# First layer begun in five parts of columns, each with its part of w_ada, input and queries' weights

### What does this kernel compute?

```python
def trunk_layer(x, ctx, c, c_ctx, p, ang_r, ang_c, need_ctx):
    shift, scale, gate = jnp.split(jax.nn.silu(c) @ p['w_ada'] + p['b_ada'], 3, axis=-1)
    shift_c, scale_c, gate_c = jnp.split(jax.nn.silu(c_ctx) @ p['w_ada'] + p['b_ada'], 3, axis=-1)
    h = x * (1.0 + scale[:, None, :]) + shift[:, None, :]
    hc = ctx * (1.0 + scale_c) + shift_c
    (a_q, ...) = jnp.split(h @ p['w_in'], pts, axis=-1)
    (ca_q, ...) = jnp.split(hc @ p['w_in'], pts, axis=-1)
    ...
```

### What does the change do?

The first pieces of w_ada are cut by columns into five parts: chunks 0, 1, 2-3, 4-5 and 6-7. Each piece holds shift and scale of its chunks. The input turned (xT) and the queries' weights (QW) come from one array, chunk by chunk, behind the piece of the same part. The queries' weights leave the ring. GpSimd takes no part in the first scaled input: ScalarE makes the first 256 tokens of each chunk, VectorE the others. TensorE does the queries of part n-1 around the w_ada products and the turning of part n; one PSUM bank is zeroed instead of two.

```diff
-ADA_FIRST = [(0, 0), (0, 2), (0, 1), (0, 3)]
+ADA_FIRST = [(0, 1), (1, 2), (2, 4), (4, 6), (6, 8)]
-FIRST_PIECES = [x for n in range(2) for x in [(f"a{l}ada{j}", 4096) for l, j in ADA_FIRST[2 * n:2 * n + 2]] + [
-    (f"a0qa{n}", 2048)]]
+FIRST_PIECES = [(f"a0f{n}", 2048 * (b - a)) for n, (a, b) in enumerate(ADA_FIRST)]
...
+        FX = r3(arena[:, ma.at + 5120:ma.at + 5120 + 8192], 8)
+        xT, QW = FX[:, :, 0:512], FX[:, :, 512:1024]
...
             fetch(cc, cT, d_cc)
-            load("a0ada0")
-            fetch(BADA[:, 0:24], pa[0][:, 0:24], d_bada)
-            fetch(cst[:, C_ID:C_MASK], consts[:, C_ID:C_MASK], d_id)
-            load("a0ada2")
-            for n in range(2):
-                x = slice(2048 * n, 2048 * n + 2048)
-                fetch(arena[:, XT0:XT0 + 4096][:, x], xinT[:, x], d_xt[n])
-                load("a0ada3" if n == 0 else "a0qa1")
+            for n, (k0, k1) in enumerate(ADA_FIRST):
+                load(f"a0f{n}")
+                if n == 0:
+                    fetch(BADA[:, 0:24], pa[0][:, 0:24], d_bada)
+                    fetch(cst[:, C_ID:C_MASK], consts[:, C_ID:C_MASK], d_id)
+                fetch(FX[:, k0:k1, :], r3(first, 8)[:, k0:k1, :], d_first[n])
...
-            def q_half(n, t):
-
-                w = use(f"a0qa{n}", 4)
+            def first_queries(n, t):
+
+                p.wait_ge(landed(d_first[n]))
                 b = psum("dense", 0, "q", t) if n else bank("dense", 0, "q", t)
-                for k in range(4):
-                    p.wait_ge(ht_made(0, 4 * n + k, t // 2))
-                    ins = mm(b, hT[:, 4 * n + k, 128 * t:128 * t + 128], w[:, k, :], n + k == 0, n + k == 4)
+                for k in range(*ADA_FIRST[n]):
+                    p.wait_ge(ht_made(0, k, t // 2))
+                    ins = mm(b, hT[:, k, 128 * t:128 * t + 128], QW[:, k, :], k == 0, k == 7)
                 return ins
...
                 if l == 0:
-                    for n in range(2):
-                        ada_products(n, "pf", *ADA_FIRST[n])
-                    for n in range(2):
+                    for n in range(len(ADA_FIRST)):
+                        first = (1, 2)[n == 2]
+                        for t in range(first if n else 0):
+                            first_queries(n - 1, t)
+                        ada_products(n, "pf", f"a0f{n}")
+                        for t in range(first, first + 1 if n else 0):
+                            first_queries(n - 1, t)
                         ada_columns(n, "ps", "pf")
-                    q_half(0, 0)
-                    q_half(0, 1)
-                    ada_products(2, "pf", *ADA_FIRST[2])
-                    q_half(0, 2)
-                    ada_products(3, "pf", *ADA_FIRST[3])
-                    ada_columns(2, "ps", "pf")
-                    q_half(0, 3).then_inc(dn_pe.hit(0, GROUP[0][("qh", 3)]), 1)
-                    ada_columns(3, "ps", "pf")
+                        for t in range(first + 1, 4 if n else 0):
+                            first_queries(n - 1, t)
...
+                    for n, (k0, k1) in enumerate(ADA_FIRST):
+                        ada_rows(n, "pf", 256 * (k1 - k0))
+                        a.wait_ge(landed(d_first[n]), dense_dve(0, "ps", n))
+                        for kk in range(k0, k1):
                             e.activation(hT[:, kk, 0:256], xT[:, kk, 0:256], ACT.Identity, scale=sc3[:, 8 + kk, 1:2],
-                                         bias=sc3[:, kk, 1:2]).then_inc(ht_act.hit(0, kk // 2), 1)
+                                         bias=sc3[:, kk, 1:2]).then_inc(ht_act.hit(0, kk), 1)
...
+            def first_sum(n):
+                k0, k1 = ADA_FIRST[n]
+                k = k1 - k0
+                v.wait_ge(dense_done(0, "ps", n), landed(d_bada, 0), dense_dve(0, "ps", n - 1) if n else None)
+                e.tensor_reduce(AS[:, 0:4 * k].rearrange("p (a b) -> p a b", b=2), psum("dense", 0, "ps", n)[:, 0:256 * k].rearrange(
+                    "p (i g r) -> p i r g", i=2 * k, g=4)[:, :, 0:2, :], AX, ALU.add).then_inc(v.own(), 1)
+                v.wait_ge(v.now())
+                for i in range(2):
+                    ins = stt(r3(SCOL[0], 24)[:, 8 * i + k0:8 * i + k1, :], r3(AS[:, 2 * k * i:2 * k * i + 2 * k], k), float(i),
+                              BADA[:, 8 * i + k0:8 * i + k1].unsqueeze(2).to_broadcast([128, k, 2]), ALU.add, ALU.add)
+                ins.then_inc(dn_dve.hit(0, BY_DVE[0][("ps", n)]), 1)
...
-            for i in range(2):
-                e.memset(ps[i], 0.0).then_inc(pt_zero.hit(0, i), 1)
+            e.memset(ps[0], 0.0).then_inc(pt_zero.hit(0, 0), 1)
```

More of the change, by code:

```diff
@@ L222, in take, with build_program @@
         return self.arena[:, self.at - n:self.at]
-def build_program(nc, wf, consts, cT, xin, xinT, pa, ra, rpost, pb, rfin, out):
+def build_program(nc, wf, consts, cT, xin, first, pa, ra, rpost, pb, rfin, out):
     with ExitStack() as ctx:
@@ L246, in build_program @@
         CX = arena[:, SB - 2048:SB]
-        XT0 = SB - 4096
         PT4 = [X[:, 0:512], X[:, 512:1024]]
@@ L311, in build_program @@
         XR = [mm_.take(1024) for _ in range(2)]
-        xT = r3(arena[:, XT0:XT0 + 4096], 8)
         mw = Mem(arena, mg_at)
@@ L397, in build_program @@
         lane_sem = {x: sem("own_" + x) for x in ("act", "dve", "pool")}
-        d_cc, d_id, d_cst, d_mask, d_fr, d_out = (ev(n, k) for n, k in (
-            ("d_cc", 16), ("d_id", 16), ("d_cst", 16), ("d_mask", 16), ("d_fr", 16), ("d_out", 32)))
+        d_cc, d_id, d_cst = (ev(n, k) for n, k in (("d_cc", 16), ("d_id", 16), ("d_cst", 16)))
         d_bada, d_par, d_row, d_sw, d_bs, d_rp, d_pb = (ev(n, 16, 16) for n in (
             "d_bada", "d_par", "d_row", "d_sw", "d_bs", "d_rp", "d_pb"))
-        d_xt = [ev(f"d_xt{i}", 16) for i in range(2)]
+        d_first = [ev(f"d_first{i}", 16) for i in range(len(ADA_FIRST))]
         d_xr = [ev(f"d_xr{i}", 16, 16) for i in range(2)]
@@ L411, in landed @@
             return e.end(l)
+        d_mask, d_fr, d_out = (after(x, k) for x, k in zip(d_first, (16, 16, 32)))
         cs_tanh, cs_ready = ev("cs_tanh", 1), ev("cs_ready", 1)
-        pt_zero = after(cs_ready, 2)
+        pt_zero = after(cs_ready, 1)
         mg_sum = ev("mg_sum", 54)
@@ L419, in build_program @@
         FLAT = [[g for step in s for g in step if g[0] not in ("hx", "w1", "w2")] for s in DENSE]
-        FIRST = [("pf", 0, "A"), ("pf", 1, "A"), ("ps", 0, "V"), ("ps", 1, "V"), ("pf", 2, "A"), ("pf", 3, "A"),
-                 ("ps", 2, "V"), ("qh", 3, "-"), ("ps", 3, "V")]
+        FIRST = [(g, n, kind) for n in range(len(ADA_FIRST)) for g, kind in (("pf", "A"), ("ps", "V"))]
         FLAT[0] = FIRST + FLAT[0]
@@ L443, in seven_sum @@
             return dense_dve(l, n, "w" + s)
-        ht_act, ht_dve, ht_pool, ht_pe = ev("ht_act", 4, 8), ev("ht_dve", 10, 8), ev("ht_pool", 2), ev("ht_pe", 0, 8)
+        ht_act, ht_dve, ht_pool, ht_pe = ev("ht_act", 8, 8), ev("ht_dve", 8, 8), ev("ht_pool", 0), ev("ht_pe", 0, 8)
         sv_stats, sv_rstd, sv_norm, ys_done = (ev(n, 4, 2) for n in ("sv_stats", "sv_rstd", "sv_norm", "ys_done"))
@@ L701, in piece_done @@
             out = {}
-            for n, (l, j) in enumerate(ADA_FIRST):
-                out[f"a{l}ada{j}"] = dense_done(0, "pf", n)
+            for n in range(len(ADA_FIRST)):
+                out[f"a0f{n}"] = dense_done(0, "pf", n)
             for n, (l, j) in enumerate(ADA_LATER):
@@ L706, in piece_done @@
             for l in range(2):
-                if l == 0:
-                    out["a0qa0"], out["a0qa1"] = dense_done(0, "qh", 3), dense_done(0, "q", 3)
                 out[f"a{l}qa"], out[f"a{l}kv"] = dense_done(l, "q", 3), dense_done(l, "lr", 0)
@@ L763, in build_program @@
         PASS = [[0, 1, 2, 3], [1, 0, 3, 2]]
[L765 to L768, removed]
         def ht_made(l, kk, s):
[L771 to L774, removed]
+            return (ht_dve if s else ht_act).at(l, kk)
         def merge_start(l):
@@ L877, in token, with ada_products @@
                 return ins
-            def ada_products(n, g, l, j):
-                w = use(f"a{l}ada{j}", 8)
-                p.wait_ge(cs_ready.at(0, 0), pt_zero.at(0, n) if g == "pf" and n < 2 else None)
+            def ada_products(n, g, name):
+                w = use(name, 8)
+                p.wait_ge(cs_ready.at(0, 0), pt_zero.at(0, 0))
                 b = bank("dense", 0, g, n)
@@ L884, in ada_products @@
                     r = 32 * (kk % 4)
-                    ins = mm(b[r:r + 2, :], cs3[:, kk, :], w[:, kk, :], kk < 4, kk >= 4)
+                    ins = mm(b[r:r + 2, 0:w.shape[2]], cs3[:, kk, :], w[:, kk, :], kk < 4, kk >= 4)
                 ins.then_inc(dn_pe.hit(0, GROUP[0][(g, n)]), 1)
@@ L890, in ada_columns @@
                 b = bank("dense", 0, g, n)
-                for i in range(4):
+                for i in range(2 * (ADA_FIRST[n][1] - ADA_FIRST[n][0]) if g == "ps" else 4):
```

(66 more changed lines are left out.)

### What did one profiled run look like?

How to read it: one execution, slowest core, us unless ns; L and a number is a source line. 1 busy time by engine, 2 the same in 40 slices (tenths; PEclk the granted TensorE clock), 3 DMA queues, 4 the chain that set the end, 5 groups by cost and what they waited for, 6 DMA issues and landing times.

```text
span 1542.9 us, 20421 instructions
## 1 busy us (share of the span) xinstructions
PE 1491.6 (97%) x8416; PEld 1125.4 (73%) x8416; DVE 754.8 (49%) x1546; ACT 430.0 (28%) x846; POOL 287.9 (19%) x314
## 2 busy tenths in 40 slices
PE   6989999999999999999999999999999999999997
PEld 2578776455788884655968988588888758888873
DVE  1266655552634333532646721375687217568721
ACT  1132354423121220131335430134223213422320
POOL 0234102210566431130112211110100101010010
PEclk9999999999999999999999999999999999999999
DMA  8632224300122213331322253422412342231231
GB/s 367 232 156 110 110 110 164 137 28 17 66 99 108 95 55 113 139 110 55 116 104 110 110 219 127 191 110 110 152 69 110 120 166 110 110 146 75 99 119 41
DMA packets 17376, 184.31 MB, mean 119 GB/s; under 512 B 2306, under 2 KB 2818, under 8 KB 4740
## 3 DMA queue, kind: packets, MB, share of 16 engines
q1 hardware_dynamic: 17284, 183.01, 31.2%
HBM read 181.95 MB, written 1.05 MB: 119 GB/s over the span
## 4 chain that ended last, share of the span: by engine, by line
PE 90%; ACT 3%; issue 2%; DVE 2%; DMA 1%; POOL 1%; SPq 0%; POOLq 0%; ACTq 0%; DVEq 0%
PE ps L850 87%; PE ps L905 3%; DMA arena<-in_wf 1%; POOL arena L2607 1%; ACT arena L1459 1%; DVE arena L1933 1%; ACT L1887 0%; ACT L1885 0%; DVE arena L1927 0%; DVE arena L1930 0%; ACT arena L1755 0%; ACT arena L1885 0%; ACT arena L1771 0%; ACT L1773 0%; ACT L1771 0%
## 5 line engine op out<-in xcount | busy, mean ns | idle before, releaser
L850 PE MATMUL ps<-arena 128*128 128x256 f32 (+9 forms) x7924 | 1441.7, 366 | 36.1 <-DMA arena<-in_wf 13.2
L850 PEld LDWEIGHTS ps<-arena 128*128 128x128 f32 (+6 forms) x7924 | 1072.7, 178 | 374.3 <-issue 235.7
L2607 POOL TENSOR_TENSOR arena<-arena 128x256 f32<-128x256 f32 (+6 forms) x254 | 254.3, 1022 | 822.2 <-DVE arena L1933 392.9
L1933 DVE SCALAR_TENSOR_TENSOR arena<-arena 128x256 f32<-128x256 f32 (+4 forms) x482 | 237.7, 546 | 114.7 <-ACT arena L1653 18.2
L1459 ACT ACTIVATE arena<-ps 128x512 f32<-128x512 f32 (+3 forms) x312 | 149.8, 499 | 481.7 <-PE ps L850 392.7
L1927 DVE TENSOR_TENSOR arena<-arena 128x1024 f32<-128x1024 f32 (+12 forms) x253 | 204.9, 836 | 160.0 <-ACT arena L1459 91.0
L1933 DVE SCALAR_TENSOR_TENSOR arena<-arena,ps 128x256 f32<-128x256 f32 (+2 forms) x109 | 47.5, 445 | 151.9 <-PE ps L850 92.2
L1927 DVE TENSOR_TENSOR arena<-ps,arena 128x512 f32<-128x512 f32 (+16 forms) x141 | 60.0, 450 | 124.1 <-PE ps L850 115.4
L905 PEld LDWEIGHTS ps<-arena 128*128 128x128 f32 x488 | 55.6, 141 | 33.0 <-issue 20.5
L905 PE MATMUL ps<-arena 128*128 128x128 f32 x488 | 72.0, 277 | 6.3 <-DVE arena L1927 2.0
L1930 DVE TENSOR_SCALAR arena<-arena 128x256 f32<-128x256 f32 (+9 forms) x181 | 62.1, 378 | 15.7 <-POOL arena L2607 10.8
(11 more groups left out here) (96 smaller groups left out, 295.6 us busy)
## 6 DMA issues: line engine op xcount, KB each, us to landing
arena<-in_wf SPq DMA_DIRECT2D x69, 2048.0 KB, 8.0
arena<-in_wf SPq DMA_DIRECT2D x22, 1024.0 KB, 7.1
arena<-in_wf SPq DMA_DIRECT2D x2, 1152.0 KB, 7.8
arena<-in_xinT SPq DMA_DIRECT2D x2, 1024.0 KB, 16.0
arena<-in_xin SPq DMA_DIRECT2D x4, 512.0 KB, 3.7
arena<-in_rp SPq DMA_DIRECT2D x2, 1024.0 KB, 8.1
arena<-in_consts SPq DMA_DIRECT2D x1, 1410.0 KB, 19.5
arena<-in_pa SPq DMA_DIRECT2D x2, 532.0 KB, 9.8
```

The costliest lines, as they stand in the source:

```text
L850: return e.matmul(o, l, r, start=start, stop=stop, skip_group_check=True)
L1933: return e.scalar_tensor_tensor(out=o, in0=x, scalar=s, in1=y, op0=op0, op1=op1)
L2607: return e.tensor_tensor(o, x, y, op)
```

### How fast was the old version?

| | |
|---|---|
| time, median of 3 runs | 1541.52 us (1540.02 to 1543.2) |
| profiled execution, span | 1542.9 us |
| PE busy | 1491.6 us, 97% of the span |
| DVE, ACT, POOL busy | 49%, 28%, 19% |
| PEclk in all 40 slices | 9 (90% of full speed or more) |
| HBM traffic | 119 GB/s mean, 367 GB/s in the first slice |
| chain that ended last | PE 90%, ACT 3%, issue 2%, DVE 2%, DMA 1%, POOL 1% |

### Faster or slower?

The kernel needs nearly the same time, 0.26% less.

The changed kernel takes 1537.68 us (median of 10 runs, 1535.16 to 1541.61) beside 1542.44 us (median of 10 runs, 1540.02 to 1546.22) for the kernel before on the same chip. The ratio is 0.9974, 95% interval 0.9963 to 0.9986: 0.26% faster.

The account below looks back on a forecast made before the run. The first 54 us were taken as bound by the first landing, then engine handovers, then TensorE. Queries ending 5.2 us early, less about 1 us for slow products, gave 1541.5 - 4.2 = 1537.3 us, range 1534.8 to 1541.0.

Parts of the forecast that it names:

- The first product starts near 6.7 us instead of 9.19.: Kernel start: a first piece of 1 MB should land near 6.7 us; TensorE's first product started at 9.19 us before.
- Queries of the part before fill the waits.: After part one is turned and scaled, by about 11 us, TensorE always has the previous part's queries to fill waits.
- The weights of parts three and four hold TensorE for 0.5 us each.: First layer: w_ada weights landing near 17 and 24.5 us make TensorE wait about 0.5 us for each of these parts.
- The queries end near 49 us, some 1 us later for products at the slow rate.: End of first stage: near 49 us, 5.2 us early, with w_ada at 2 us per 512 columns; about 1 us set against.
- The allowance of 1 us: About 1 us set against the gain, as sums and queries between 11 and 16 us may run at the slow rate.
- The tenths that the prediction named for extra waits: Some tenths of a us, set against the 5.2 us by which the queries end early.
- its sum of 4.2 us: The whole kernel's predicted gain: 1541.5 - 4.2 = 1537.3 us.
- The gain stays to the end.: After the queries: what follows is chained to TensorE, its pieces fetched no later than now, so the gain stays.
- The strongest way to slower: Five handovers instead of two each idle TensorE 1.3 us and drop its rate: 1545 us; slower had chance 0.07.
- 8 us on both together: Loss assumed in the slower case, from TensorE's idle handovers and slow-rate products, giving 1545 us.

### Why was the prediction right?

The main cause of the measured 4.8 us (interval 2.2 to 5.7 us): TensorE is idle for 4.5 us less before the first layer's queries are done, 8.85 us instead of 13.33 us. Of that, 2.73 us come from the first landing, 1 MB instead of 2 MB. The other 1.75 us are the waits behind it, 2.39 us instead of 4.14 us: while TensorE would wait for a part's sums and scaled input, it does the queries of the part before. ScalarE's copy of the last query tile, which marks the end of the queries, moves from 54.46 to 49.97 us, and TensorE's waits around 100 us still come 4.5 us earlier.

- **The first product starts near 6.7 us instead of 9.19.** It started at 6.46 us. That the early start counts in full was shown with the first part's input and queries' weights fetched ahead of its piece of w_ada: the start came 1.12 us later, the end of the queries 1.34 us later.
- **Queries of the part before fill the waits.** True for all but the first handover between engines (0.59 us for the copy of the sums and 1.33 us for the scaled input) and one wait of 0.47 us. With the same parts, but the queries of each part only behind its own sums, the kernel took 1548.17 us, 7.0 us over the kernel before beside it, and the queries ended at 62.25 us.
- **The weights of parts three and four hold TensorE for 0.5 us each.** This step missed, by little: no w_ada piece after the first was waited for. The one wait of that size, 0.47 us, was for the scaled input of the third part, made by ScalarE. By the order of the code two query products, 1.7 us, come between that wait's end at 24.16 us and part four's w_ada products, so these start near 25.9 us (an estimate), behind the 24.5 us at which the prediction let their weights land. This miss probably hangs together with the next one, though no run shows it: without the 2.2 us of slow products that follow there, part four's products would have started near 23.7 us, ahead of that landing.
- **The queries end near 49 us, some 1 us later for products at the slow rate.** The copy of their last tile started at 49.97 us, as added up, but by errors of opposite sign. From 10.93 to 15.86 us TensorE did two query products and one group of w_ada products. At the later rates, 0.86 us for a query product and about 1 us for 256 columns of w_ada, that is 2.7 us, and it took 4.9. The allowance of 1 us was 1.2 us too small for that stretch. Against it stand 0.5 us of waits that did not come and some 0.3 us from later w_ada products that took 1.9 us and not 2 for 512 columns. The tenths that the prediction named for extra waits are not in its sum of 4.2 us either.
- **The gain stays to the end.** The waits around 100 us have the same lengths in both traces (1.74, 0.27, and 2.46 against 2.52 us), 4.5 us earlier in the changed kernel. Further on the two traces drift apart by clock losses and by 1.6 us of unexplained steps, mostly at the cost of the execution before, so the gain can't be followed to the last microsecond.
- **The strongest way to slower**, handovers that each leave TensorE idle and also cost it its rate, happened here at the first handover alone, but is real. Without the weaving the waits were 7.2 us longer and the work took 5.1 us more, 3.3 us of it in two stretches at a granted clock of 0.50 to 0.81, where the prediction had put 8 us on both together. It did not come behind each handover: two of the five were followed by products at the full rate.

Predicted were 1537.3 us, measured 1537.68 us. That closeness is partly luck: the ten runs of the changed kernel spread over 6.45 us. They follow the mean granted clock, 1535.2 us for the three runs at 0.999, 1537.3 to 1538.2 us for the four at 0.998, 1539.9 to 1541.6 us for the three at 0.995 and 0.996.

Both halves of the change are needed. With chunks 0 and 1 in one part of 2 MB, and all else woven, the time was 1541.52 us, a ratio of 1.0 (0.999 to 1.0009) to before: beside the changed kernel 2.84 us of idle time and 1.0 us of longer work came back.

### What carries over to other kernels?

At the start of a kernel bound by one engine, the wait for the first transfer is paid in full, so cut that transfer small; here 1 MB instead of 2 MB brought 2.7 us. Cutting into more parts multiplies the handovers between engines. Here that paid only because the bound engine had work of the part before for each of them: a wait costs its length, and on TensorE it may be followed by a lower clock. To judge a change of a few microseconds compare a mark just behind the changed stretch in the two traces, not the spans of two single executions.

### What did the runs show of the hardware?

- The same product at two rates: a record of a 128x512 float32 product took 0.85 us at 10.6 us and 0.41 us at 28.5 us in the kernel without weaving, and 0.79 us at 40.1 us, where the granted clock was 0.50. At the start the rows say 1.00, yet the durations are near those of the lower level, 1.2 GHz. In such a trace, before the column first moves, trust durations and not the column. On this the Trainium skill, TensorE: Matmul & The Clock Gate, section "What's actually happening", says that the throttled state is the default and activity releases it; the durations here agree. The same page of the Trainium skill, section "Seeing it yourself", warns that the trace's clock events have been observed to be unreliable on trn2; the 1.00 beside 0.85 us per record agrees with that.
- What TensorE did before sets the rate of the first products: with twelve products of 128 columns ahead of them, the first eight w_ada products took 1.3 us instead of 1.89 us. Behind the next two waits, 0.60 and 1.32 us, the granted clock was 0.50 again, from 11 to 13 us.
- Low clock came behind short waits, and not in each execution: behind a wait of 2.5 us for the same landing one execution was granted 0.58 for 4 us and lost 1.7 us, the other 1.00. Waits of 0.72 and 1.34 us, with 0.66 us of products between them, were followed by 1.00 at 28.48 us and by 0.50 at 40.12 us of one and the same execution. What decides between the two is not shown.
